# Two early convolution weight tiles, and the third group of the WKV solve in another buffer

**Profiler page.** One profiled execution on the slowest core, in us unless ns is written; L12 is line 12 of the kernel. 1 busy time (PEld: TensorE's weight loads), 2 busy tenths in 40 slices (PEclk: granted clock), 3 DMA queues, 4 the chain that ended last, 5 costly groups with the idle time before them and its releaser, 6 DMA issues. The chain is left out here.

```text
span 1059.5 us, 17425 instructions; the slowest of 8 cores (1041.5 to 1059.5 us)
## 1 busy us (share of the span) xinstructions
PE 843.7 (80%) x7173; PEld 597.4 (56%) x7173; DVE 654.7 (62%) x968; ACT 373.1 (35%) x591; POOL 267.8 (25%) x308
## 2 busy tenths in 40 slices
PE   5859999979497967998991799486878875849995
PEld 2437777874253426776770544454637864328884
DVE  0547888613478874699995778893107353138885
ACT  1053333103333024686781002232413302046773
POOL 0261111000445340536453000592029200000000
PEclk9969999768898879999885678698999887879998
DMA  9623222253675051264416946435420134969980
GB/s 264 212 82 97 80 80 80 60 186 141 209 231 197 20 209 65 96 212 134 152 58 187 353 169 235 161 128 211 169 92 23 63 103 132 320 264 305 335 332 20
DMA packets 53727, 171.30 MB, mean 162 GB/s; under 512 B 3536, under 2 KB 25360, under 8 KB 44688
## 3 DMA queue, kind: packets, MB, share of 16 engines
q1 hardware_dynamic: 51920, 145.02, 41.2%
q10 hardware_dynamic: 1728, 25.17, 6.3%
HBM read 155.99 MB, written 14.19 MB: 161 GB/s over the span
## 5 line engine op out<-in xcount | busy, mean ns | idle before, releaser
L213 DVE TENSOR_TENSOR ff_w_lo<-fu_raw,ff_w_hi 128x2048 fp32r<-128x2048 f32 x33 | 75.4, 2292 | 11.3 <-ACT ff_w_hi L209 11.3
L293 PE MATMUL ada_ps<-ada_w,ada_wide 128*128 128x512 f32 x128 | 62.5, 648 | 23.8 <-DMA ada_w<-in_w_ada 23.8
L136 PE MATMUL cv_ps<-h_hi,cv_w_hi 128*128 128x512 f32 x160 | 65.6, 410 | 12.7 <-POOL h_lo L428 11.3
L209 ACT ACTIVATE ff_w_hi<-fu_raw 128x2048 fp32r<-128x2048 f32 x33 | 63.2, 1917 | 17.4 <-PE ff_pu L2269 12.2
L586 DVE SCALAR_TENSOR_TENSOR cv_acc<-cv_pad,vec,cv_acc 128x512 f32<-128x512 f32 (+1 forms) x96 | 65.7, 684 | 4.0 <-POOL cv_pad L492 1.1
L136 PE MATMUL cv_ps<-h_hi,cv_w_lo 128*128 128x512 f32 x160 | 63.8, 399 | 0.0
L136 PE MATMUL cv_ps<-h_lo,cv_w_hi 128*128 128x512 f32 x160 | 63.4, 397 | 0.0
L293 PEld LDWEIGHTS ada_ps<-ada_w,ada_wide 128*128 128x128 f32 x128 | 26.3, 210 | 56.5 <-issue 52.8
L136 PE MATMUL rw_pa<-h_hi,rw_w_hi 128*128 128x512 f32 x128 | 53.3, 416 | 4.5 <-DVE rw_w_lo L1410 4.5
L136 PE MATMUL rw_pa<-h_hi,rw_w_lo 128*128 128x512 f32 x128 | 52.0, 406 | 0.0
L136 PE MATMUL rw_pa<-h_lo,rw_w_hi 128*128 128x512 f32 x128 | 52.0, 406 | 0.0
(11 more groups left out here) (395 smaller groups left out, 2119.0 us busy)
## 6 DMA issues: line engine op xcount, KB each, us to landing
fu_raw<-in_w_gu SPq DMA_DIRECT2D x22, 1024.0 KB, 12.5
ada_w<-in_w_ada SPq DMA_DIRECT2D x8, 2048.0 KB, 12.9
wk_ring<-in_w_m ACTq DMA_DIRECT2D x8, 2048.0 KB, 9.5
rw_w<-in_w_rkv SPq DMA_DIRECT2D x8, 1664.0 KB, 8.4
cv_w_raw<-in_w_xbc SPq DMA_DIRECT2D x24, 512.0 KB, 3.6
fu_raw<-in_w_down SPq DMA_DIRECT2D x11, 1024.0 KB, 11.4
dt_z_w<-in_w_z SPq DMA_DIRECT2D x4, 2048.0 KB, 13.6
wk_ring<-in_w_ada ACTq DMA_DIRECT2D x4, 2048.0 KB, 8.7
```

Source lines behind the costliest of these rows:

```text
L136: last = pe.matmul(out, a[:, k, :], b[:, k, :], start=(k == 0 and n == 0), stop=(k == KD - 1 and n == len(terms) - 1))
L209: act.activation(hi[:, u % self.SLOTS_HI, :], self.raw[:, u % self.SLOTS_RAW, :], ACT.Copy).then_inc(self.high, 1)
L213: dve.tensor_tensor(lo[:, u % self.SLOTS_HI, :], self.raw[:, u % self.SLOTS_RAW, :], hi[:, u % self.SLOTS_HI, :].bitcast(F32), ALU.subtrac ...
L293: last = pe.matmul(self.ps[:, n % self.banks, :], self.wide[:, k, :], wt[:, k, :], start=(k == 0), stop=(k == KD - 1))
```

**Starting point.**

| what | us |
|---|---|
| median of 3 runs (lowest to highest) | 1061.35 (1058.24 to 1062.91) |
| profiled execution | 1061.31 |
| its span on the slowest core, core 1 | 1059.5 |
| spans of all cores | 1041.5 to 1059.5 |
| TensorE busy in the span | 843.7 (80%) |
| VectorE busy | 654.7 (62%) |
| ScalarE busy | 373.1 (35%) |
| GpSimd busy | 267.8 (25%) |

**Task.**

```python
h = rmsnorm(x, p['norm1_w']) * (1 + sc1) + sh1
proj = h @ p['w_in']
z, xbc, dt_raw, rw, gates = jnp.split(proj, [o1, o2, o3, o4], axis=-1)
y_m, ssm_f, ssm_b = mamba_branch(z, xbc, dt_raw, ssm_f, ssm_b, p)   # convolution of xbc first
y_r, wkv_f, wkv_b = rwkv_branch(rw, shifted, wkv_f, wkv_b, p)
...
def step(s, inp):                                                    # WKV, one token
    rt, wt, kt, vt, kkt, at = inp
    sa = jnp.einsum('dbhij,dbhj->dbhi', s, -kkt)
    s = s * wt[..., None, :] + sa[..., None] * (kkt * at)[..., None, :] + vt[..., None] * kt[..., None, :]
    return s, jnp.einsum('dbhij,dbhj->dbhi', s, rt)
```

**Change tried.** The two slots of raw convolution weights move into z's buffer, which is free until the phase after the convolution, and tiles 0 and 1 are loaded at the end of modulation's loads. In WKV the third group is laid into w_, VectorE's own solving buffer, so ahead of it group 1 must be closed: LAY moves from ahead of PO 1 to ahead of Z 2, BACK from ahead of Z 6 to ahead of TT 6, and the shares 1 and 2 of group 1 move ahead of Z 0 and T 0. ScalarE's wait at V 0 is gone.

```diff
-    def __init__(self, nc, sem, ctx, tag, n, width, source):
-        self.n, self.source = n, source
+    def __init__(self, nc, sem, ctx, tag, n, width, source, raw):
+        self.n, self.source, self.raw = n, source, raw
         self.w_in = [sem(f"{tag}_w_in{s}") for s in (0, 1)]
         self.high, self.low = sem(tag + "_w_high"), sem(tag + "_w_low")
-        self.raw = ctx.enter_context(nc.sbuf_tensor(tag + "_w_raw", [P, 2, width], F32))
         self.hi = ctx.enter_context(nc.sbuf_tensor(tag + "_w_hi", [P, 2, width], F32R))
         self.lo = ctx.enter_context(nc.sbuf_tensor(tag + "_w_lo", [P, 2, width], F32R))
...
         sp.dma_start(self.raw[:, t % 2, :], self.source(t)).then_inc(self.w_in[t % 2], 16)
     def arrived(self, eng, t):
-        eng.wait_ge(self.w_in[t % 2], 16 * (t // 2) + 16)
+        if t >= 2:
+            eng.wait_ge(self.w_in[t % 2], 16 * (t // 2))
     def round_tile(self, act, t):
         self.arrived(act, t)
...
         dve.tensor_tensor(self.g.mod[:, cols], self.pt[:, 0:cols.stop - cols.start], self.g.v("b_shift")[:, cols], ALU.add)
-def phase_modulation(nc, sem, io, g):
+def phase_modulation(nc, sem, io, g, conv_raw):
     cond_in, cond_ready = sem("cond_in"), sem("cond_ready")
     x_in, summed, mean_done, inv_done = (sem("ada_" + n) for n in ("x_in", "summed", "mean", "inv"))
     squared, added = ([sem(f"ada_{what}{share}") for share in (0, 1)] for what in ("squared", "added"))
     SHARES = (range(0, KD // 2 - 1), range(KD // 2 - 1, KD))
+    conv_in = sem("ada_conv_in")
     with ExitStack() as ctx:
         sq = ctx.enter_context(nc.sbuf_tensor("ada_sq", [P, 2, 2, T], F32))
         ada = Modulation(nc, sem, ctx, io, g, "ada1", (SHIFT1, SCALE1), slots=4, banks=2)
...
                 if n == 1:
                     sp.dma_start(g.h[:, :, :], io["x_t"].rearrange("k p t -> p k t")).then_inc(x_in, 16)
             constants.load(sp)
+            for t in (0, 1):
+                sp.dma_start(conv_raw[:, t, :], io["w_xbc"][t]).then_inc(conv_in, 16)
+            sp.wait_ge(conv_in, 32)
         @block.tensor
         def _(pe):
...
 X_TILES, B_TILES = range(0, KI), range(KI, KI + M_GROUPS)
-def phase_conv(nc, sem, io, g, h, tok, b_chan, c_chan):
+def phase_conv(nc, sem, io, g, h, tok, b_chan, c_chan, raw):
     n_tiles = KI + 2 * M_GROUPS
...
         sb = lambda n, shape: ctx.enter_context(nc.sbuf_tensor("cv_" + n, shape, F32))
         pad, acc, res = sb("pad", [P, 2, SLOTS, OWN + 2 * PAD]), sb("acc", [P, 2, SLOTS, OWN]), sb("res", [P, 3, T])
         wrapped = sb("wrapped", [P, M_GROUPS, 2 * PAD])
-        weights = SplitStream(nc, sem, ctx, "cv", n_tiles, KD * P, lambda t: io["w_xbc"][t])
+        weights = SplitStream(nc, sem, ctx, "cv", n_tiles, KD * P, lambda t: io["w_xbc"][t], raw)
         norm = FirstNorm(nc, sem, ctx, g, h)
         ps = ctx.enter_context(nc.psum_tensor("cv_ps", [P, 2, T], F32))
         pt = ctx.enter_context(nc.psum_tensor("cv_pt", [P, 2, T], F32))
...
         @block.sync
         def _(sp):
-            for t in range(n_tiles):
+            for t in range(2, n_tiles):
                 if t >= TURNED + 2:
                     sp.wait_ge(full, t - 1)
-                elif t >= 2:
+                else:
                     sp.wait_ge(weights.low, t - 1)
                 weights.load(sp, t)
...
     LAY, BACK = "lay", "back"
     BY_POOL = SOLVE_GROUPS - 1
     SOLVE = {("KT", 0): ((0, LAY),), ("NT", 8): ((0, 0), (0, 1)), ("NT", 6): ((0, 2), (0, 3)), ("NT", 7): ((0, 4),),
-             ("PO", 0): tuple((0, n) for n in range(5, 10)) + ((1, LAY), (1, 0)),
-             ("PO", 1): ((BY_POOL, LAY),) + tuple((1, n) for n in range(1, 9)), ("Z", 2): ((1, 9),), ("Z", 6): ((BY_POOL, BACK),)}
+             ("PO", 0): tuple((0, n) for n in range(5, 10)) + ((1, LAY), (1, 0)), ("Z", 0): ((1, 1),), ("T", 0): ((1, 2),),
+             ("PO", 1): tuple((1, n) for n in range(3, 9)), ("Z", 2): ((1, 9), (BY_POOL, LAY)), ("TT", 6): ((BY_POOL, BACK),)}
     UNITS = [("GR", 0), ("GR", 1), ("GM", 0), ("GM", 1), ("PO", 0), ("PO", 0), ("PO", 1), ("PO", 1)] + [("AD", n) for n in range(4)]
     unit_of = {key: n for n, key in reversed(list(enumerate(UNITS)))}
     group_of = lambda c: c // 4
...
         u_, rows = kv[:, 0:2, :], ab[0:1, 1, 3].rearrange("p j t -> p (j t)")
         z, tt, x_ = (later[:, 2 * n:2 * n + 2, :] for n in range(3))
         xo = g.x[:, :].rearrange("p (s w) -> p s w", w=W)
-        u_pool = kv[:, 0:2, :].rearrange("p n w -> p (n w)").rearrange("p (i k) -> p i k", k=QB)
         w_pool = g.x[:, :].rearrange("p (i k) -> p i k", k=QB)
         ps = ctx.enter_context(nc.psum_tensor("wk_ps", [P, RING, 2, 512], F32))
         block = ctx.enter_context(nc.Block())
...
                     pool.memset(parity[QB * h:QB * h + QB, b:b + 1], 1.0 if h % 2 == b else 0.0).then_inc(marked, 1)
             n, done = P, 0
             pool.wait_ge(marked, 2 * 4)
-            v, w = v_pool[:, :, :], w_pool
+            v, w, u = v_pool[:, :, :], w_pool, w_[:, :, :]
             pool.memset(w, 0.0).then_inc(prepared, 1)
             pool.wait_ge(prepared, 1)
             pool.memset(w.rearrange("p i k -> p (i k)")[:, 0:QB * QB:QB + 1], 1.0).then_inc(prepared, 1)
...
             pool.wait_ge(chosen_ways, 1)
             pool.wait_ge(prepared, 2)
             forth, back = (ways[:, way, BY_POOL:BY_POOL + 1] for way in (PLAIN, TURNED))
-            pool.tensor_scalar(v, u_pool.rearrange("p i k -> p k i"), back, None, ALU.mult).then_inc(prepared, 1)
+            pool.tensor_scalar(v, u.rearrange("p i k -> p k i"), back, None, ALU.mult).then_inc(prepared, 1)
             pool.wait_ge(prepared, 3)
-            pool.tensor_scalar(u_pool, u_pool, forth, None, ALU.mult).then_inc(prepared, 1)
+            pool.tensor_scalar(u, u, forth, None, ALU.mult).then_inc(prepared, 1)
             pool.wait_ge(prepared, 4)
-            pool.tensor_tensor(v, v, u_pool, ALU.add).then_inc(prepared, 1)
+            pool.tensor_tensor(v, v, u, ALU.add).then_inc(prepared, 1)
             pool.wait_ge(prepared, 5)
             for k in range(QB - 1, 0, -1):
                 q = part_pool[0:n, 0:k * (QB - k)].rearrange("p (i c) -> p i c", c=QB - k)
...
                     else:
                         act.activation(slot[:, A_HAT:V_PLANE + 1:V_PLANE - A_HAT], got, ACT.Copy).then_inc(act_done, 1)
                     continue
-                if x == "V" and c == 0:
-                    act.wait_ge(prepared, 5)
                 if x == "Y":
                     half, u = TILES[c]
                     dst = y[:, 0 if u == 0 else 1, D // 2 * half:D // 2 * half + D // 2]
...
                 n = tiles.stop - tiles.start
                 for c in range(tiles.start, tiles.stop):
                     dve.wait_ge(dve_done, DVE["NT", c])
-                dst = u_pool if gr == BY_POOL else u_at(gr)
+                dst = w_ if gr == BY_POOL else u_at(gr)
                 near = (v_pool if gr == BY_POOL else w_)[:, 0:PAIRS * n, :]
                 blocks = nt[:, tiles, :].rearrange("p c (j w) -> p (c j) w", w=WC)
                 then(dve.tensor_scalar(near, blocks[:, :, 0:QB], parity[:, 0:1], None, ALU.mult))
...
                     y_tok = sb(mamba, "y_tok", [P, M_INNER])
                     g.squares, g.rstd = y_tok[:, 0:2 * T].rearrange("p (s t) -> p s t", t=T), y_tok[:, 2 * T:3 * T]
-                    run(phase_modulation, io, g)
+                    conv_raw = z[:, :].rearrange("p (s m) -> p s m", s=2)
+                    run(phase_modulation, io, g, conv_raw)
                     last_state = sb(mamba, "last_state", [P, 2, 2, GI])
                     with ExitStack() as scan:
                         xb_tok = sb(scan, "xb_tok", [P, SLOTS, M_INNER + M_GROUPS * M_STATE])
                         b_chan, c_chan = (sb(scan, n, [P, M_GROUPS, OWN]) for n in ("b_chan", "c_chan"))
                         with ExitStack() as conv:
                             h = tuple(sb(conv, "h1_" + part, [P, KD, T], F32R) for part in ("hi", "lo"))
-                            run(phase_conv, io, g, h, xb_tok, b_chan, c_chan)
+                            run(phase_conv, io, g, h, xb_tok, b_chan, c_chan, conv_raw)
                         dts = {n: sb(scan, n, [P, SLOTS, 64]) for n in DT_PARTS}
                         dts["edec_o"] = sb(scan, "edec_o", [P, OTHERS, M_HEADS])
                         dts["keep"] = sb(scan, "keep", [P, 2, OTHERS, M_HEADS])
```

**Estimate beforehand.** The prediction took two waits as the bounds: ScalarE's for the first weight tile and V's for GpSimd in WKV. It summed 4.7 + 15 to 19.5 us, gave 1 us back, and forecast 1042 us, range 1036 to 1049.

**Effect.** Run time went down by 1.0%.

The changed kernel takes 0.9895 of the time before, interval 0.9855 to 0.9935: with 1062.49 us as the median of seven runs before, that is 1051.3 us, 11.2 us less. The prediction was 1042 us, so a little over half of the forecast gain arrived.

What follows compares the result with a forecast made beforehand.

Steps and rivals of the forecast that it cites:

- The step that failed first: Start of the convolution: with the first weight tile already loaded in modulation, ScalarE starts at once, about 4.7 us earlier.
- this stage: WKV solve up to the third Z: V waits for nothing, Z comes at 704.5 to 706 us against 720.66, 15 us saved.
- The second step: WKV solve: TensorE's 14.0 us output product begins near 676.5 us, not 690.3, and decides mix, near 690.5 us.
- VectorE's group done: WKV solve: VectorE, without GpSimd beside it, has the second group's steps done near 685 us.
- closing and layout: WKV, ahead of the third Z: closing of group 2, 10.5 us undisturbed, and the third group's layout, 3.3 us.
- T was delayed: WKV solve: shares 1 and 2, moved forward, delay T by about 1.5 us.
- The third step: WKV, late solve: the turning back goes from before Z to behind it, counted as nothing.
- The 1 us set aside for GpSimd's later solve: WKV behind the third Z: GpSimd slows VectorE's later small operations, giving back 1 us.
- The strongest way to the other side: GpSimd's later solve slows VectorE and the turning back lands on the chunk chain: 19 us and 3 more lost, 1064 us; slower 0.02.

**Why the prediction was wrong in size.**

The direction was right; the gain was forecast as 19 us and measured as 11.2.

**Main cause of the measured outcome: GpSimd's solve no longer runs beside VectorE's, and V no longer waits for GpSimd.** From the first Z to the third, the stage went from 56.9 to 44.6 us, 12.3 us less, and with the WKV part of the change alone the kernel took 0.9858 of its time. Before, two things ended this stage. VectorE's steps of the second group ran beside GpSimd: the same 54 step instructions kept it busy for 34.6 us before and for 19.3 us after (a step of 207 elements 0.76 us against 0.37 us), and it reached the multiplication of mix 44.9 us after the first Z, where now its steps are done after 20.6 us. Beside them stood ScalarE's wait of 17.8 us ahead of the first V. This wait was removed alone, by giving the third group an idle buffer: the stage stayed at 57.1 us and the kernel at 1.0022 of its time, so the wait was not what held the kernel. It had to go all the same: with it, TensorE's output product, which mix is multiplied by, ended at 704.3 us, 40.5 us after the first Z, so VectorE's steps alone could have brought mix forward by about 4 us only (an estimate from these rows; no run removed GpSimd's work alone). The shares of the second group were also moved forward, and this order was not run alone either. By the rows it was not needed for mix: in the old order and at the undisturbed pace the steps would be done about 29.5 us after the first Z (an estimate: begun 8.4 us after it, 36.4 us long, less 15.3 us), just ahead of the product of the changed kernel at 30.2 us. The prediction had this stage right in kind: it named both waits, and took the later of the two for mix.

**The step that failed first: "ScalarE starts at once: about 4.7 us earlier", taken whole into the sum.** The first convolution product was evicted only 1.3 us earlier (19.2 us after modulation instead of 20.5), and with the early tiles alone the kernel took 0.9974 of its time, an interval that holds no change. The start did move. But before, VectorE had finished scaling h (5.4 us) just when GpSimd began, or was at the last scaling; an earlier GpSimd meets it, the scalings spread to 12.6 us and GpSimd's low parts of h from 9.95 to 12.67 us. Holding GpSimd back until the scalings were done brought them to 5.39 us again, with ScalarE still beside them. The same two engines had been seen to slow each other in the WKV rows, 0.76 us against 0.37 us, and the prediction used that there and not here. The Trainium skill, page "SBUF — State Buffer", section "Who interferes with whom", says that a VectorE instruction with at most one SBUF input, outside the 2-port modes, does not contend with GpSimd; its section "Summary: rules for kernel authors" says that with two SBUF inputs, while GpSimd reads SBUF, the one issued second fully blocks until the first is done. The scaling has two, h and the reciprocal norm, and the trace agrees: beside GpSimd single scalings last 1.75 to 2.86 us instead of 0.75 us, and single low parts 1.72 us instead of 1.28 us.

**The second step: the product of PO 1 begins at "near 676.5 us", 12.7 us after the first Z.** It began 15.9 us after it on core 1, and mix came 30.2 us after the first Z instead of 26.7. Two terms behind it were right: VectorE's group done after 20.6 us (21 forecast), closing and layout 13.85 us (13.8 forecast). What was missing is TensorE's idle time of 3.4 us within R and the slower clock after it, in which the last matmuls ahead of the product took 1.98 us instead of 1.10 us. Together these are 4.3 us, more than the 3.2 us by which the product came late, so the forecast was about 1 us too long for the rest: X, for one, took 3.7 us at the lower clock behind the old stall and takes 2.3 us without it (0.76 and 1.55 us), and T was delayed by 0.9 us and not 1.5 (VectorE's row of it starts 4.6 us after the first Z instead of 3.7). In the kernel before, R ran some 14 us later against the first Z (22 us behind it instead of 8), when the 4 MB of weights had landed; moved forward it runs through them. With 2 MB issued later the idle time fell to 2.2 us and the stage to 41.6 us, inside the 40.7 to 42.2 us that the prediction gives when counted from the first Z; that it falls inside is in part luck, as a gap stood there still. That TensorE waits there for its own next instructions is argued and not shown. It is the reading of two things: nothing else ended the wait, and the trace has one 16,384-byte packet of an instruction queue there, which on core 1 starts 4.9 us after X in the change and 3.4 us after X with the later weights, and in both TensorE goes on 2.4 us after that start. The Trainium skill, page "Runtime: NRT & Kernel Launch", section "Instruction fetch mechanics", says that each engine refills its instruction memory in 16 KiB blocks through a DMA queue of its own and that this is mostly hidden. The packet's size agrees; if the reading is right, hidden it is not here. About 2 us of the gap stay unexplained by the weights.

**The third step: the turning back, "I count nothing".** With it put back ahead of Z 6, the stretch from the third Z to the phase's end took 163.2 us instead of 166.4 in the traces; over all kernels the new place cost 1 to 2 us from the third Z to the ninth. In the kernel's time the difference could not be seen (0.9892 against 0.9895). The 1 us set aside for GpSimd's later solve cannot be told from it.

Added up from the stages: 1.3 and 12.3 us gained, 1.5 lost behind the third Z (164.9 to 166.4), 12.1 us, against 11.2 measured. The difference is within the interval of the ratio, 4 us on either side, but the stretch behind the third Z scatters by 3 us, so the close agreement is no proof of the 1.5. The prediction's own sum has a slip of 0.2 us: 4.7 and 15 are 19.7, not 19.5; it moves nothing. The strongest way to the other side, all of it given back behind the third Z, did not happen: GpSimd's later solve ended at 751 us, 20 us before its next work.

**What to carry to other kernels.**

When two things end a stage side by side, removing the one that is longer in the list of waits can be worth nothing until the other goes too, as here (1.0022); follow the engine that arrives last, and count its instruction times, not only its waits. Before a start is moved forward, list what ran alone in the time that it moves into: here GpSimd met VectorE (scalings of 5.4 us became 12.6 us) and small matmuls met 4 MB of weights (3 us, which the stage won back when half of them came later). A gap inside a run of many short matmuls that ends with "issue" deserves a look at what the DMA engines carry just then.

**What was not expected of the hardware.**

- Eight scalings of 128x512 by VectorE took 5.39 us alone and 12.62 us with GpSimd working on the same kind of data, and GpSimd's eight subtractions took 9.94 us alone and 12.67 us: both lose.
- Beside GpSimd's steps of the solve, VectorE's steps took 0.65 to 0.76 us whatever their size, from 240 elements (0.41 us alone) down to 31 (0.19 us alone).
- In the middle of R's short matmuls of 64x64, TensorE stood 1.3 to 3.9 us on the eight cores (2.8 to 3.6 us on cores 0 to 3) while 4 MB of weights arrived, and 1.0 to 2.3 us with half of them issued later.
